# Fused two-block transformer kernel: the second block's first projections read the unnormalised residual and are scaled by 1/rms afterwards; the last down group of each feed-forward is spread over four PSUM tiles

**Trace summary.** The page is one execution under the profiler, slowest core; times in us unless marked ns, Lnnn a source line. Parts: engine busy times, 40 slices in busy tenths (PEclk is TensorE's granted clock), DMA queues, the critical chain, the costliest instruction groups (busy, mean ns, idle before and its releaser), DMA issues.

```text
span 2927.7 us, 32348 instructions
## 1 busy us (share of the span) xinstructions
PE 2729.2 (93%) x12464; PEld 2248.9 (77%) x12464; DVE 1167.2 (40%) x1384; ACT 584.6 (20%) x942; POOL 1074.8 (37%) x500
## 2 busy tenths in 40 slices
PE   5999988798999999999799999999979999999995
PEld 4777778786888888888587877777868888888884
DVE  6354248724333333333750045446262222222225
ACT  3122435412111100101302044441220000000001
POOL 2422145433344344434443322222434334434442
PEclk8998887799999999999999999999989999999997
DMA  6322000111111111111021100002101111111111
GB/s 247 130 87 86 29 29 0 57 36 36 51 50 43 50 50 47 47 50 50 22 111 36 50 30 29 30 35 86 51 22 43 50 50 50 43 50 50 43 50 58
DMA packets 35181, 158.37 MB, mean 54 GB/s; under 512 B 4032, under 2 KB 4288, under 8 KB 32448
## 3 DMA queue, kind: packets, MB, share of 16 engines
q1 hardware_dynamic: 32976, 139.60, 13.7%
q10 hardware_dynamic: 2160, 18.16, 1.5%
HBM read 149.35 MB, written 8.39 MB: 54 GB/s over the span
## 4 chain that ended last, share of the span: by engine, by line
PE 81%; issue 8%; POOL 3%; DVE 3%; ACT 2%; DMA 1%; SPq 0%; POOLq 0%; ACTq 0%; DVEq 0%
PE ps L442 21%; PE ps L443 21%; PE ps L446 20%; PE ps L477 4%; PE ps L479 4%; PE ps L478 4%; PE ps L772 1%; PE ps L649 1%; PE ps L798 1%; DMA raw<-wstream 1%; POOL w_hi L369 1%; PE ps L591 1%; PE ps L604 1%; POOL xw L425 1%; POOL w_lo L372 1%
## 5 line engine op out<-in xcount | busy, mean ns | idle before, releaser
L369 POOL TENSOR_TENSOR w_hi<-raw,ones 128x1024 fp32r<-128x1024 f32 x210 | 414.8, 1975 | 1680.9 <-PE ps L446 1218.5
L442 PE MATMUL ps<-h_hi,w_hi 128*128 128x512 f32 x2016 | 791.1, 392 | 28.8 <-DVE h_lo L1181 12.2
L443 PE MATMUL ps<-h_lo,w_hi 128*128 128x512 f32 x2016 | 788.9, 391 | 0.0
L446 PE MATMUL ps<-h_hi,w_lo 128*128 128x512 f32 x2016 | 623.9, 391 | 0.0
L372 POOL TENSOR_TENSOR w_lo<-raw,w_hi 128x1024 fp32r<-128x1024 f32 x210 | 533.0, 2538 | 16.5
L442 PEld LDWEIGHTS ps<-h_hi,w_hi 128*128 128x128 f32 x2016 | 381.2, 189 | 114.4 <-issue 23.9
L446 PEld LDWEIGHTS ps<-h_hi,w_lo 128*128 128x128 f32 x2016 | 380.8, 189 | 79.8
L443 PEld LDWEIGHTS ps<-h_lo,w_hi 128*128 128x128 f32 x2016 | 381.2, 189 | 78.6
L442 PE MATMUL ps<-act_hi,w_hi 128*128 128x512 f32 x704 | 276.2, 392 | 12.1 <-DVE act_lo L1494 11.2
L443 PE MATMUL ps<-act_lo,w_hi 128*128 128x512 f32 x704 | 275.5, 391 | 0.0
L1490 DVE TENSOR_TENSOR act_f<-silu_u,ps 128x1024 f32<-128x1024 f32 x44 | 53.7, 1221 | 507.2 <-PE ps L446 506.0
(11 more groups left out here) (262 smaller groups left out, 2896.2 us busy)
## 6 DMA issues: line engine op xcount, KB each, us to landing
raw<-wstream SPq DMA_DIRECT2D x210, 512.0 KB, 3.3
ada_rest<-ada SPq DMA_DIRECT2D x8, 2048.0 KB, 8.3
ada_first<-ada SPq DMA_DIRECT2D x8, 1024.0 KB, 24.5
xw<-x_t SPq DMA_DIRECT2D x2, 2048.0 KB, 13.4
xw<-x_t ACTq DMA_DIRECT2D x1, 4096.0 KB, 13.0
x_spill<-xw ACTq DMA_DIRECT2D x1, 4096.0 KB, 13.5
xw<-x_spill ACTq DMA_DIRECT2D x1, 4096.0 KB, 12.7
out<-xw ACTq DMA_DIRECT2D x8, 512.0 KB, 2.6
```

What stands on the lines that cost most here:

```text
L369: pool.tensor_tensor(w_hi[s][:, :], raw[s][:, :], ones[:, :].broadcast_to([P, 1024]), ALU.mult).then_inc(w_split, 1)
L442: pe.matmul(ps_out[:, sl], w_hi[s][:, wsl], hi[:, first_k + k, sl], start=a, stop=False)
L443: pe.matmul(ps_out[:, sl], w_hi[s][:, wsl], lo[:, first_k + k, sl], start=False, stop=False)
L446: mm = pe.matmul(ps_out[:, sl], w_lo[s][:, wsl], hi[:, first_k + k, sl], start=False, stop=z)
```

**Starting point.**

| what | us |
|---|---|
| median of 3 runs | 2929.84 |
| lowest, highest | 2926.57, 2938.97 |
| span of the profiled execution | 2927.7 |
| TensorE busy in it | 2729.2 (93%) |
| VectorE busy | 1167.2 (40%) |
| GpSimd busy | 1074.8 (37%) |
| ScalarE busy | 584.6 (20%) |
| mean granted TensorE clock | 0.956 |

**Task.**

```python
def first_block(...):
    ...
        x = x + gate_f * ((jax.nn.silu(u) * v) @ w_down[l])
    return rms_norm(x, final_norm_g)

def hybrid_layer(h, ...):
    u = rms_norm_2(h, mix_pre_g)
    z = jnp.einsum('bsd,de->bse', u, w_in)
    ...
    p, q, k, v = z[..., :o1], z[..., o1:o2], z[..., o2:o3], z[..., o3:o4]
    gate_a, gate_b = z[..., o4:o5], z[..., o5:]
    ya = jnp.einsum('bsc,cd->bsd', pool_mixer(p, pool_mix, pool_scale), w_branch_a)
    yb = jnp.einsum('bsc,cd->bsd', diff_attention(q, k, v, ...), w_branch_b)
    m = jax.nn.sigmoid(gate_a) * ya + jax.nn.sigmoid(gate_b) * yb
    h = h + rms_norm_2(jnp.einsum('bsd,de->bse', m, w_out), mix_post_g)
    u = rms_norm_2(h, ffn_pre_g)
    f = jax.nn.silu(jnp.einsum('bsd,df->bsf', u, w_ffn_gate)) * jnp.einsum('bsd,df->bsf', u, w_ffn_up)
    h = h + rms_norm_2(jnp.einsum('bsf,fd->bsd', f, w_ffn_down), ffn_post_g)
    return h
```

**Modification.**

- h_hi and h_lo are made from x times the two gains without 1/rms, right behind each tile of the last down group. The four pooling projections and the four q projections use them; VectorE multiplies their results by 1/rms (rbc) later.
- While branch A's products run, VectorE and ScalarE rebuild h_hi and h_lo with 1/rms for the k, v and gate projections.
- Each tile is squared once; GpSimd adds the plain squares between its weight splits, VectorE the squares weighted by the squared gain.
- The first block's normalised output (x) is no longer formed at the join: x is spilled unnormalised and scaled after it is read back, during the output product, where the second spread now stands.
- The last down group uses ps0 to ps3 in turn, and the first of its two k tiles is computed for two outputs before act_lo of the second is there.

```diff
-        for k in range(KD - 1):
-            pool.wait_ge(sg_ready, k + 1)
-            if k == 0:
-                pool.tensor_copy(sg_sum[:, :], sg[0][:, :]).then_inc(sg_added, 1)
-            else:
-                pool.wait_ge(sg_added, k)
-                pool.tensor_tensor(sg_sum[:, :], sg_sum[:, :], sg[k % 2][:, :], ALU.add).then_inc(sg_added, 1)
-        splits(U_POOL, U_FFN2 + 2)
+        def add_sqf(k):
+            pool.wait_ge(sq_ready, KD * SQ_RUN["fin"] + k + 1)
+            if k > 1:
+                pool.wait_ge(sq_added, (KD - 1) * ADD_RUN["fin"] + k - 1)
+            pool.tensor_tensor(sq_sum[:, :], (sq_sum if k > 1 else sqf[0])[:, :], sqf[k][:, :],
+                               ALU.add).then_inc(sq_added, 1)
+        for k in range(1, 4):
+            add_sqf(k)
+        split(U_POOL, 0, U_POOL // 2)
+        for k in range(4, 6):
+            add_sqf(k)
+        split(U_POOL + 1, 1, U_POOL // 2)
+        for k in range(6, KD):
+            add_sqf(k)
+        splits(U_POOL + 2, U_FFN2 + 2)
...
+            def last_down(unit):
+                pe.wait_ge(f["act_ready"], 2 * FG - 1)
+                pe.wait_ge(f["act"], 2 * FG - 1)
+                pe.wait_ge(w_split, 2 * unit + 2)
+                for n in range(2):
+                    unit_tile(ps[n], 0, 1, n * 2 * P, act_hi, act_lo, stop=False)
+                pe.wait_ge(f["act_ready"], 2 * FG)
+                for n in range(KD):
+                    s, off = n // 4, (n % 4) * 2 * P
+                    if n == 4:
+                        pe.wait_ge(w_split, 2 * unit + 4)
+                    if n >= 4:
+                        pe.wait_ge(f["dn_free"], 8 * (FG - 1) + (n - 3))
+                    if n < 2:
+                        mm = unit_tile(ps[n], s, 1, off + P, act_hi, act_lo, first_k=1, start=False)
+                    else:
+                        mm = unit_tile(ps[n % 4], s, 2, off, act_hi, act_lo)
+                    mm.then_inc(unit_done if n % 4 == 3 else f["dn_full"], 1)
...
-            down(FG, u0 + 6 * FG - 2)
-        ffn_phase(ffn[0], U_FFN1, KD)
-        pe.wait_ge(sq_added, (KD - 1) * (ADD_RUN[2] + 1))
-        sums(ps[0], sq_sum, True, False)
-        pe.wait_ge(sg_added, KD - 1)
-        sums(ps[1], sg_sum, True, False)
-        pe.wait_ge(sq_ready, KD * (SQ_RUN[2] + 1))
-        sums(ps[0], sq[1], False, True).then_inc(stat_ready, 1)
-        pe.wait_ge(sg_ready, KD)
-        sums(ps[1], sg[1], False, True).then_inc(stat_ready, 1)
-        pe.wait_ge(rinv_ready, 3)
-        spread(ps[2], inv_rms[0])
-        pe.wait_ge(rinv_ready, 4)
-        spread(ps[3], inv_rms[1])
-        first_pair(U_POOL, h_hi, h_lo, h_ready, 2 * KD)
-        gemm(4, U_POOL, h_hi, h_lo, pl_free, first=1)
+            last_down(u0 + 6 * FG - 2)
+        ffn_phase(ffn[0], U_FFN1, H_N1)
+        def tiles_of_unit(dst, s, first, end, count=None):
+            for k in range(first, end):
+                if count is not None:
+                    pe.wait_ge(h_ready, count + k + 1)
+                mm = unit_tile(dst, s, 1, k * P, h_hi, h_lo, first_k=k, start=(k == 0), stop=(k == KD - 1))
+            return mm
+        pe.wait_ge(w_split, 2 * U_POOL + 2)
+        pe.wait_ge(ffn[0]["dn_free"], 8 * (FG - 1) + 5)
+        tiles_of_unit(ps[0], 0, 0, KD, H_RAW).then_inc(unit_done, 1)
+        pe.wait_ge(w_split, 2 * U_POOL + 4)
+        pe.wait_ge(ffn[0]["dn_free"], 8 * (FG - 1) + KD)
+        tiles_of_unit(ps[1], 1, 0, 6)
+        pe.wait_ge(sq_added, (KD - 1) * (ADD_RUN["fin"] + 1))
+        sums(ps[2], sq_sum, True, True)
+        pe.wait_ge(sgf_added, KD)
+        sums(ps[3], sg_sum, True, True).then_inc(stat_ready, 1)
+        tiles_of_unit(ps[1], 1, 6, KD).then_inc(unit_done, 1)
+        pe.wait_ge(w_split, 2 * U_POOL + 6)
+        pe.wait_ge(pl_free, 2 + 1)
+        tiles_of_unit(ps[0], 0, 0, 4)
+        pe.wait_ge(rinv_ready, INV_RUN["fin"] + 1)
+        spread(ps[3], inv_rms[0])
+        tiles_of_unit(ps[0], 0, 4, KD).then_inc(unit_done, 1)
+        pe.wait_ge(w_split, 2 * U_POOL + 8)
+        pe.wait_ge(pl_free, 2 + 2)
+        tiles_of_unit(ps[1], 1, 0, KD).then_inc(unit_done, 1)
         gemm(4, U_Q, h_hi, h_lo, q_free)
         pe.wait_ge(pl_w, 16)
         for g in range(4):
+            pe.wait_ge(rbc_ready, 1)
             pe.wait_ge(pl_pooled, g + 1)
             pe.wait_ge(pl_ready, g - 1) if g >= 2 else None
             for h in range(2):
...
             mm.then_inc(pl_mixed, 1)
         pe.wait_ge(pl_ready, 4)
         branch(U_BR_A, br_hi, br_lo, ba_full, ba_free)
-        gemm(8, U_KV, h_hi, h_lo, kv_free)
+        pe.wait_ge(w_split, 2 * U_KV + 2)
+        pe.wait_ge(kv_free, 1)
+        tiles_of_unit(ps[0], 0, 0, KD, H_REN).then_inc(unit_done, 1)
+        pe.wait_ge(w_split, 2 * U_KV + 4)
+        pe.wait_ge(kv_free, 2)
+        tiles_of_unit(ps[1], 1, 0, KD).then_inc(unit_done, 1)
+        gemm(8, U_KV, h_hi, h_lo, kv_free, first=1)
...
-        first_pair(U_OUT2, h_hi, h_lo, mx_ready, 0, dst=(ps[2], ps[3]))
-        gemm(KD, U_OUT2, h_hi, h_lo, o2_free, first=1)
+        first_pair(U_OUT2, h_hi, h_lo, h_ready, H_MX, dst=(ps[2], ps[3]))
+        gemm(4, U_OUT2, h_hi, h_lo, o2_free, first=1)
+        pe.wait_ge(o2_free, 2 + 2)
+        pe.wait_ge(rinv_ready, INV_RUN["x"] + 1)
+        spread(ps[3], inv_x)
+        gemm(KD, U_OUT2, h_hi, h_lo, o2_free, first=2)
         norm(4)
+        pe.wait_ge(x_made, KD)
         for k in range(KD):
             tile_sum(5, k)
-        pe.wait_ge(rinv_ready, 6)
+        pe.wait_ge(rinv_ready, INV_RUN[5] + 1)
         spread(ps[NORM_BANK[5]], inv_rms[0])
-        ffn_phase(ffn[1], U_FFN2, 3 * KD)
+        ffn_phase(ffn[1], U_FFN2, H_N5)
...
-        squares(2, x, lambda k: act.wait_ge(ffn[0]["dn_free"], 8 * (FG - 1) + k + 1), gain=lambda k: col("final_g", k))
+        act.wait_ge(gains_ready, 1)
+        for k in range(KD):
+            act.wait_ge(ffn[0]["dn_free"], 8 * (FG - 1) + k + 1)
+            act.activation(h_hi[:, k, :], x[:, k, :], ACT.Copy, scale=gain_3[:, k:k + 1]).then_inc(h_hi_ready, 1)
+            act.activation(sqf[k][:, :], x[:, k, :], ACT.Square).then_inc(sq_ready, 1)
+        act.dma_start(x_spill, x).then_inc(spilled, 16)
+        root_table()
+        act.dma_start(pool_w[:, :, :], pool_mix).then_inc(pl_w, 16)
+        act.sem_inc(pl_free, 2)
+        act.wait_ge(unit_done, U_POOL + 1)
+        act.activation(pool_p[:, 0, :], ps[0][:, :], ACT.Copy).then_inc(pl_free, 1)
         act.wait_ge(fin_ms, 1)
-        root(inv_rms[0], ps[1], eps_sq)
-        root(inv_rms[1], ps[0])
-        norm_split(2)
-        act.sem_inc(pl_free, 2)
-        for t in range(4):
+        root(inv_rms[0], ps[3], eps_sq)
+        root(inv_x, ps[2])
+        act.wait_ge(unit_done, U_POOL + 2)
+        act.activation(pool_p[:, 1, :], ps[1][:, :], ACT.Copy).then_inc(pl_free, 1)
+        act.wait_ge(rb_ready, INV_RUN["fin"] + 1)
+        act.activation(rbc[:, :], ps[3][:, :], ACT.Copy).then_inc(rbc_ready, 1)
+        for t in range(2, 4):
...
+                act.wait_ge(ren_scaled, 2 * i + (s + 1))
+                act.activation(h_hi[:, 2 * i + s, :], ren[s][:, :], ACT.Copy).then_inc(h_hi_ready, 1)
...
-                    residual(n, ps[2 + n % 2]).then_inc(f["dn_free"], 1)
+                    residual(n, ps[n % 4 if last else 2 + n % 2]).then_inc(f["dn_free"], 1)
                     if last and n:
-                        add_square(last_norm, n - 1)
+                        finished(n - 1)
+                if last:
+                    finished(KD - 1)
...
+        chain.step(dve.tensor_tensor(final_g2[:, :], col("final_g", 0, 8), col("final_g", 0, 8), ALU.mult))
+        dve.tensor_tensor(gain_3[:, :], col("final_g", 0, 8), col("pre_g", 0, 8), ALU.mult).then_inc(gains_ready, 1)
+        def raw_low(n):
+            dve.wait_ge(h_hi_ready, H_RAW + n + 1)
+            dve.wait_ge(gains_ready, 1)
+            dve.scalar_tensor_tensor(h_lo[:, n, :], x[:, n, :], gain_3[:, n:n + 1], h_hi[:, n, :].bitcast(F32),
+                                     ALU.mult, ALU.subtract).then_inc(h_ready, 1)
+        ffn_phase(ffn[0], True, U_FFN1,
                   lambda n, acc: dve.scalar_tensor_tensor(x[:, n, :], acc[:, :], gate_f[:, n:n + 1], x[:, n, :],
-                                                          ALU.mult, ALU.add))
-        chain.step(dve.tensor_tensor(gain_3[:, :], col("final_g", 0, 8), col("pre_g", 0, 8), ALU.mult))
-        dve.wait_ge(stat_ready, 4)
-        chain.step(dve.tensor_scalar(inv_rms[0][:, :], ps[0][:, 0:QUART], EPS, None, ALU.mult))
+                                                          ALU.mult, ALU.add), raw_low)
         chain.wait()
-        dve.tensor_tensor(ps[1][:, 0:QUART], ps[1][:, 0:QUART], inv_rms[0][:, :], ALU.add).then_inc(fin_ms, 1)
-        norm(2)
-        norm(3, 1)
-        norm_split(2, 2, x, lambda k: gain_3[:, k:k + 1])
-        dve.wait_ge(rb_ready, 4)
         for k in range(KD):
```

(137 more changed lines are left out.)

4 lines of the change are left out of this document (removed).

**Estimate beforehand.** TensorE was taken to bound the kernel almost everywhere. Gains of 22 us at the join and 2.7 us at the second down group, less 1 us at the key projection, made 24 us: 2906 us, range 2898 to 2918.

**Outcome.** Run time went down by 0.55%.

The changed kernel took 2915.39 us (median of 10 runs, 2908.58 to 2925.08) against 2929.62 us for the kernel before (10 runs, 2925.75 to 2938.97). The ratio is 0.9945, with a 95% interval of 0.9932 to 0.9958: about 16 us faster, 12 to 20 us. The forecast was 24 us.

What follows compares the result with a forecast made beforehand.

Steps and rivals of the forecast that it cites:

- The wait for act_lo: Before each feed-forward's last down group: 5.6 us of waiting, of which two down tiles run early fill 2.7 us.
- the price of stalls between the last act_lo and the third projection: At the join: about 45 us of work after the change, no stalls in the sum, 0 to 8 us allowed.
- the right pair, VectorE beside GpSimd: At the eight rescaled tiles: three passes each within branch A's 43.5 us; a subtraction took 3.16 us beside GpSimd, 1.22 alone.
- the spreads: At the join: two at 3.6 us each, one moving into the third projection, one to the output product; 7.2 us charged.
- the stretch before: From the first feed-forward's last down group to the second block's third projection, in the kernel before: 74.5 us.
- the first key projection's copy: First key projection starts about 1 us later, because ScalarE copies one more tile before it frees the bank.
- That the clock might keep up: Over TensorE's shorter idle stretch: the clock may also stay up; left out of the sum, no size given.
- The strongest other side: At the eight rescaled tiles: 24 x 3.16 = 76 us against 43.5 us, late splits of 5 us; 37 us lost, 2943 us.

**Why the prediction was right in sign and range, and its gain too high by a third of the forecast.**

**The main cause of the gain.** At the join of the blocks TensorE waits less for the statistics and does less work for them, and before each last down group it waits less for the low half of the activation (act_lo). Measured apart: with the join alone changed the kernel kept a ratio of 0.9969 (0.9956 to 0.9981), 10.2 us by the stages of its trace; with the new down group alone 0.9967 (0.9954 to 0.9980), 7.6 us by stages. Their sum, 17.8 us, is what both together gave by stages (17.9 us; timed, a ratio of 0.9945 or 16 us). The waits at the join for the sum of squares, the inverse roots and the normalised tiles were 12.9 us; one of 6.2 us for the weighted sum of squares has taken their place. The wait for act_lo fell by 2.7 us and that for VectorE's additions by 0.8 us, and the wait for the first weight splits rose by 2.2 us. That makes 8.0 us less idle time in the stage of the join, and its busy time fell by 6.1 us, with two partition sums gone and one spread moved to the output product.

**The step that failed: the price of stalls between the last act_lo and the third projection.** The prediction counted 45 us for that stretch by work alone: 14 down tiles, 16 projection tiles, two sums. Measured were 58.9 us, from 1400.2 to 1459.1 us in the trace of the changed kernel. TensorE waited 6.2 us for VectorE's weighted sum and 2.6 us for the first weight split, 8.8 us. About 5 us more went to the clock: (1 - 0.93) x 25.5 + (1 - 0.86) x 10.9 + (1 - 0.74) x 6.4 = 5.0 us, where 0.93, 0.86 and 0.74 are the granted clocks of three windows of that trace, 25.5, 10.9 and 6.4 us long. This is an estimate: the first window also holds the wait of 2.6 us. Then 58.9 - 8.8 - 5.0 = 45.1 us: the work was counted right. The stalls and the clock behind them, 13.9 us, were priced at nothing in the sum and at 0 to 8 us in the range.

**Where the stall sat.** The prediction named the right pair, VectorE beside GpSimd, and the right size of a pass beside it, 3.2 us, but looked for it at the eight tiles of h that are rebuilt with 1/rms, where 24 passes had the 43.5 us of branch A's products. There it cost TensorE nothing: most of those passes took 1.2 us, a few 3.3 to 3.5 us, and none was waited for. It came at the sum of the weighted squares, eight dependent passes that had gone over from ScalarE and GpSimd to VectorE: they took 21.2 us, all but the last two beside GpSimd's additions of the plain squares and its weight splits. With those additions cut to 8 columns, the median pass fell from 3.20 to 1.29 us, the 6.2 us wait to 0.7 us, and the kernel was 10.1 us faster by stages than the changed one. With the two partition sums placed six k tiles later, and the spread eight, the kernel had a ratio of 0.9909 (0.9894 to 0.9923) to the kernel before, 6.8 us by stages below the changed kernel, and the 6.2 us wait was gone.

The Trainium skill, "SBUF — State Buffer", section "SBUF: two separate sides", says that VectorE and GpSimd share one port pair under an exclusive lock, and that a VectorE operation with two SBUF inputs and a GpSimd operation that reads SBUF each hold it for their whole length while the other blocks. The trace agrees in the main: a pass beside GpSimd took 3.2 us and alone 1.3 us, and GpSimd's own additions grew from 2.4 to 3.2 and 3.4 us. If one pass and one addition took turns, as an estimate from these rows, a pass would start every 1.3 + 2.4 = 3.7 us; the passes started 3.3 us apart.

**A term that was mis-sized: the spreads.** The prediction charged two spreads at 3.6 us each, from a row of 3.67 us after the output product. That row was taken at a low clock; at full clock a spread takes 1.9 us. And the kernel before did four sums and two spreads at the join, where the prediction counted two sums and two spreads. Rows of TensorE's timeline in the kernel before:

```profile
1430.59 3.60 PE L498 MATMUL ps<-sq_sum,sel 128*128 128x256 f32 x8 [5.96 <-DVE sq_sum L1167]
1434.03 1.89 PE L498 MATMUL ps<-sg_sum,sel 128*128 128x256 f32 x8
...
1442.65 3.72 PE L505 MATMUL ps<-inv_rms,const 128*128 128x256 f32 x16 [3.28 <-DVE inv_rms L1172]
```

The x16 row is both spreads in 3.7 us. So 7.2 us of spreads were charged where 3.8 us were due. The count of the sums did no harm to the difference, since the stretch before was taken whole, 74.5 us.

**What held.** The wait for act_lo fell from 5.6 to 2.9 us in each feed-forward (2.7 us forecast). The stretch from the q tiles to the output product grew by 2.5 us: the first key projection's copy came 1.45 us later behind the last q copy, where 1 us was forecast, and the other 1.0 us lies between that copy and the output product's end, where the second spread went.

**Where luck helped.** That the clock might keep up was left out of the sum; it gave about 3.2 us in two places, the spread after the output product (2.0 us, was 3.7) and the one at the end (2.0 us, was 3.5). With the 3.4 us by which the spreads were priced too high it offset almost half of the 13.9 us that were missing. The waits alone, 8.8 us, went past the 8 us allowed for stalls; that the time still fell within the range, at 2915 us of 2898 to 2918, is in part luck.

**The strongest other side** was 2943 us if every new VectorE pass took 3.16 us and TensorE waited for all of it. The premise held for six passes of the weighted sum, the last subtractions of h_lo before them and a few passes at the rebuilt tiles; and TensorE had other work for most of that time.

**What to carry to other kernels.**

When a normalisation is taken off the critical path, its statistics remain a deadline: place the step that consumes them behind as much independent TensorE work as there is. Here six k tiles more before the sums, and eight before the spread, were worth 6.8 us by stages; and by then the chain was done only 0.1 us before its sum. Before passes are given to VectorE and GpSimd at the same time, price them nearly as if they ran one after the other (here 3.3 us for a pass of 1.3 us and an addition of 2.4 us), and check each row that gives a TensorE price for the clock at which it was taken.

**What the runs showed of the hardware that I had not expected.**

- VectorE and GpSimd slowed each other almost to the sum of both: 3.2 us for a pass of 1.3 us, at the same time 3.2 to 3.4 us for an addition of 2.4 us. VectorE's pass with one tensor input did not escape: the first pass of the weighted sum (L1613) took 2.38 us beside GpSimd and 0.74 us in the kernel with the additions cut. Its additions of a PSUM tile into x, with one input in SBUF, did: all 88 of them took 1.27 to 1.29 us, also beside GpSimd.
- The same TensorE step behind the same wait took different times in different kernels. The spread after the output product stood behind a wait of 2.35 us both times and took 3.67 us in the kernel before and 2.01 us in the kernel after; the last spread of the kernel 3.52 us and 2.01 us. From the chains of waits after the output product and at the end, both of the kernel after:

```profile
2112.39 2.01 PE ps L516 x8
...
2116.74 2.01 PE ps L523 x8
```

```profile
2886.66 2.01 PE ps L523 x8
```

  The first gain was in every kernel with the new join and in none without it (739.8 to 740.0 us against 741.6 us for the stage that begins there), the second in every kernel with the new down group (61.4 to 61.6 us against 65.8 us for the last stage, of which 2.7 us are the wait for act_lo). What the engine did right before was the same work at other times; why the clock fell in one case and not in the other was not tried.
- The trace before the join varied by almost 10 us between six kernels that do the same there. Differences of spans below that need stages, or many timed runs.
